# Tiles 5 to 9 ahead of the own rows, rotations on GpSimd, four output map steps between the powers

## The chip, the cores and the metric

The kernel runs on the 8 cores of one Trainium2 chip. The metric is the device time of the slowest core in microseconds (us); the median of three runs before the change is 542.54 us (541.99 to 542.83). Engines are named as the profile names them: PE is TensorE (PEld its weight loads), DVE is VectorE, ACT is ScalarE, POOL is GpSimd, SP is the queue that issues nearly all transfers. A measurement of this kernel can tell about 0.2%, 1.1 us, from no change.

## What is computed

One block of a hybrid encoder over 2048 positions of width 1024, cut to what matters here:

```python
h = modulate(rms_norm(x, g_norm_mix), sh1, sc1)      # sh, sc, gt from silu(c) @ w_ada + b_ada
u, p = split(h @ w_in)                               # 512 channels each
y = gelu(s5_mixer(u, ...))                           # 32 groups, complex diagonal state of 64
val, gate = split(y @ w_glu + b_glu)
y_pool = multiscale_pool(p, w_pool, b_pool, pool_scale)   # trailing windows 2, 4, 8, 16
x = x + gt1 * (concat(val * sigmoid(gate), y_pool) @ w_out)
h = modulate(rms_norm(x, g_norm_ffn), sh2, sc2)
v, g = split(h @ w_up)
x = x + gt2 * ((silu(causal_dwconv(g)) * v) @ w_down)
return rms_norm(x, g_norm_final)
```

The state follows `x_t = Lambda_bar * x_{t-1} + B_bar u_t`, and the mixer's output is `Re(C x_t) + D u_t`. All is float32; products go as three products of high and low halves.

## The kernel before

Each core computes 256 positions and has no word from the others: it forms `u` for the whole past (16 tiles of 128 positions, `u_tile`), sums the past into one state, and then works on its own rows (the 256 positions and 24 ahead of them, `own_...`).

Nothing is scheduled by a program. Each engine's list is written out by hand, and semaphores couple the lists. Around the change the order is this.

- **Tiles.** For tile n SP loads `x_raw`, ACT casts it (`x_high`, L449) and squares it (`squares`, L456), DVE takes the lower half (`x_low`, L929), PE multiplies: 16 products of the high half (L1438, L1439), then 8 of the low half (L1445). In their midst stand `sum_rows` (L1385) and `sum_column` (L1392) for the norm, which `rows_out` on ACT (L466) feeds. `u_out` (L955) scales the result on DVE. PE's tile n waits for the `u_out` whose bank it reuses.
- **Own rows.** Their squares (`own_squares`), sums (`own_norm`, `own_spread`), scaling (`own_scaled`, L556) and halves (`own_high`, `own_low`) are interleaved with tiles 5 to 9. `pool_in` on PE (L1332 to L1334, 96 products) follows tile 9.
- **Input maps.** `in_step` on DVE builds `it` from `b_in`: each of the 8 steps is two products (L1028, L1031) and a sum (L1040). SP issues `b_in` when `own_scaled` is done, and the load of tile 9 behind it.
- **Powers.** In 16 rounds DVE builds tables of powers (`powers_parts`, `powers_sum`; L1006, L1009, L1014; three buffers `t_buf`), PE turns them (`flip_powers`, L1497) between the products of tiles 10 to 15, and ACT copies them to `e`. The dictionary `behind` hangs `x_low`, `u_out` and the norm's steps behind given rounds.
- **Chunk sums.** PE multiplies `u` by `e` (L1536); DVE multiplies the result out of PSUM (L1166, L1167, 64 pairs at most 0.29 us each) and `st_red` counts them. SP then loads `mod_raw`, parts of `w_ada`.
- **Output maps.** `cl` is built from `c_in`, 9 steps. POOL makes steps 0 to 3 (`channel_map`, L767 to L780), clears `t_mat` (L800) and makes step 8 (L754 to L756); DVE makes steps 4 to 7 (`out_maps`). POOL goes on with the pooling sums (L811 to L817).
- **Behind the maps.** PE's `response` (L1586) multiplies `it` by `cl`; ACT copies the result to `kern`; DVE adds the diagonal (`diagonal_in`, L1195); SP then issues 32 transfers that lay shifted copies of `kern` into `t_mat` (L419) and behind them the units of the GLU weights (`w_raw`, L345). DVE's `rotations` (L1147 to L1152, five levels) build `s_cos` and `s_sin`, with which the states are turned, scanned and turned back: `turn`, the scan, `back` (L1603). `y_within` (L1565) takes `t_mat`, `y_from_state` (L1569) the states (`x_ready`). SP's `load_mac(8)` waits until four of `mac_sums` (L1342) are done, and the 32 transfers stand behind it.
- **GLU and pooling.** ACT casts the unit (`unit_high`, L505), POOL makes the lower half (`unit_low`, L750). PE multiplies `pt` by `w_pool` (L1649) when the pooling sums are done.

## Time and profile before

| | us |
|---|---|
| median of three runs | 542.54 |
| the profiled execution | 541.91 |
| its span, core 1, the slowest | 540.3 |
| spans of all cores | 528.0 to 540.3 |
| PE, DVE, ACT, POOL busy, core 1 | 472.7, 347.2, 218.8, 84.3 |

The profile is that of core 1. PE is busy for 87% of the span. From about 347 us on PE is busy nearly without a break to 522 us. Times below are us from the start of the span.

### The profile page before, as it was taken

How to read it: one execution, taken by the hardware profiler on the slowest of the kernel's cores; microseconds unless marked ns; L12 is line 12 of the kernel's file. 1: busy time of each engine (PE TensorE's matmuls, PEld its weight loads, DVE VectorE, ACT ScalarE, POOL GpSimd, SP SyncE). 2: the span in 40 equal slices, each digit the busy share in tenths (PEclk: the TensorE clock that was granted, in tenths of full speed). 3: DMA queues.
4: the chain of work that ended last, by engine and by line, in shares of the span. 5: the costliest groups of instructions: out<-in, count | busy, mean ns of one | idle time of the engine just before them, and what ended most of it. 6: DMA issues, size and time to landing. Idle time of an engine off the chain costs nothing.

```text
span 540.3 us, 10309 instructions; the slowest of 8 cores (528.0 to 540.3 us)
## 1 busy us (share of the span) xinstructions
PE 472.7 (87%) x3510; PEld 400.7 (74%) x3510; DVE 347.2 (64%) x731; ACT 218.8 (40%) x363; POOL 84.3 (16%) x85
## 2 busy tenths in 40 slices
PE   3699989569999897497969985799999999999994
PEld 0266747349777883276739775799999999999993
DVE  4877366589689799960300128777878766776753
ACT  1452554731565132113622443453443444444443
POOL 2000000000000698403663670000000000000000
PEclk9879999979999998868888996899999999999995
DMA  8996531221210819537786841187777666665502
GB/s 211 307 333 204 175 118 40 54 86 58 75 44 7 191 47 281 158 60 204 265 235 235 292 136 39 47 273 235 232 266 240 196 195 192 193 179 176 158 2 78
DMA packets 28579, 87.97 MB, mean 163 GB/s; under 512 B 6832, under 2 KB 7984, under 8 KB 28016
## 3 DMA queue, kind: packets, MB, share of 16 engines
q1 hardware_dynamic: 27952, 86.79, 53.0%
q8 instruction: 29, 0.48, 0.3%
q10 hardware_dynamic: 576, 0.52, 0.3%
q14 instruction: 22, 0.18, 0.1%
HBM read 82.98 MB, written 1.05 MB: 155 GB/s over the span
## 4 chain that ended last, share of the span: by engine, by line
PE 67%; DVE 13%; issue 5%; DMA 5%; SPq 4%; ACT 4%; DVEq 1%; ACTq 0%
PE bank L1737 12%; PE bank L1332 10%; PE bank L1334 10%; PE bank L1333 10%; PE bank L1438 4%; SPq L419 4%; PE bank L1439 4%; PE bank L1445 3%; PE bank L1536 3%; PE bank L1342 2%; DMA mod_raw<-w_adr 2%; PE bank L1385 2%; DMA x_raw<-xu 1%; DMA w_raw<-units 1%; PE bank L1413 1%
## 5 line engine op out<-in xcount | busy, mean ns | idle before, releaser
L505 ACT CAST w_h<-w_raw 128x1024 fp32r<-128x1024 f32 x82 | 84.8, 1048 | 67.9 <-PE bank L1334 50.0
L1332 PE MATMUL bank<-h_h,w_h 128*128 128x258 f32 (+1 forms) x352 | 100.3, 285 | 8.6 <-DVE h_l L1276 8.6
L1334 PE MATMUL bank<-h_h,w_l 128*128 128x258 f32 (+1 forms) x352 | 99.7, 283 | 0.0
L1333 PE MATMUL bank<-h_l,w_h 128*128 128x258 f32 (+1 forms) x352 | 99.7, 283 | 0.0
L1020 DVE TENSOR_TENSOR w_l<-w_raw,w_h 128x1024 fp32r<-128x1024 f32 x66 | 79.8, 1222 | 21.0 <-ACT w_h L505 20.9
L1332 PEld LDWEIGHTS bank<-h_h,w_h 128*128 128x128 f32 x352 | 67.4, 191 | 9.4 <-issue 9.4
L1333 PEld LDWEIGHTS bank<-h_l,w_h 128*128 128x128 f32 x352 | 67.5, 192 | 0.0
L1334 PEld LDWEIGHTS bank<-h_h,w_l 128*128 128x128 f32 x352 | 67.2, 191 | 0.0
L1438 PE MATMUL bank<-wu_h,x_h 128*128 128x512 f32 x120 | 52.4, 437 | 10.2 <-ACT x_h L449 10.2
L1737 PE MATMUL bank<-hid_h,w_h 128*128 128x256 f32 x176 | 50.5, 287 | 2.4 <-DVE w_l L1020 2.4
L1737 PE MATMUL bank<-hid_h,w_l 128*128 128x256 f32 x176 | 50.5, 287 | 0.0
L1737 PE MATMUL bank<-hid_l,w_h 128*128 128x256 f32 x176 | 50.4, 287 | 0.0
L1439 PE MATMUL bank<-wu_l,x_h 128*128 128x512 f32 x120 | 47.9, 400 | 0.0
L750 POOL TENSOR_TENSOR w_l<-w_raw,w_h 128x1024 fp32r<-128x1024 f32 x16 | 37.8, 2374 | 42.1 <-ACT w_h L505 42.1
L1438 PEld LDWEIGHTS bank<-wu_h,x_h 128*128 128x128 f32 x120 | 23.0, 191 | 20.2 <-issue 16.9
L1737 PEld LDWEIGHTS bank<-hid_h,w_h 128*128 128x128 f32 x176 | 34.5, 196 | 2.6 <-issue 2.6
L1737 PEld LDWEIGHTS bank<-hid_l,w_h 128*128 128x128 f32 x176 | 34.4, 196 | 0.0
L1737 PEld LDWEIGHTS bank<-hid_h,w_l 128*128 128x128 f32 x176 | 34.4, 195 | 0.0
L1445 PE MATMUL bank<-wu_h,x_l 128*128 128x512 f32 x120 | 31.8, 400 | 1.4 <-DVE x_l L929 1.4
L767 POOL TENSOR_TENSOR cl<-c_in,x 128x512 f32<-128x512 f32 x4 | 4.2, 1055 | 175.3 <-PE bank L1497 175.3
L1445 PEld LDWEIGHTS bank<-wu_h,x_l 128*128 128x128 f32 x120 | 21.9, 188 | 6.8 <-issue 2.5
L1439 PEld LDWEIGHTS bank<-wu_l,x_h 128*128 128x128 f32 x120 | 23.1, 192 | 3.2
(317 smaller groups left out, 920.3 us busy)
## 6 DMA issues: line engine op xcount, KB each, us to landing
w_raw<-units SPq DMA_DIRECT2D x82, 512.0 KB, 4.8
mod_raw<-w_adr SPq DMA_DIRECT2D x24, 512.0 KB, 10.2
ada<-w_adr SPq DMA_DIRECT2D x16, 512.0 KB, 10.9
x_raw<-xu SPq DMA_DIRECT2D x16, 512.0 KB, 6.1
mod_raw<-w_ada SPq DMA_DIRECT2D x8, 512.0 KB, 5.8
x_own<-xo SPq DMA_DIRECT2D x2, 1120.0 KB, 9.3
...
```

Of the source, the lines that this page charges most:

```text
L419: sp.dma_start(tm[s * H:(s + 1) * H, gs, s * H:], kern[rows, :, 0:P - s * H]).then_inc(ld_tm[q], 16)
L505: A.copy(wh[u % NH][:], raw[u % NR][:]).then_inc(ring_hi, 1)
L750: TT(wl[u % NH][:], raw[u % NR][:], wh[u % NH][:].bitcast(F32), ALU.subtract).then_inc(ring_lo_p, 1)
L1020: TT(wl[u % NH][:], raw[u % NR][:], wh[u % NH][:].bitcast(F32), ALU.subtract).then_inc(ring_lo_d, 1)
L1332: T.matmul(out, sh, mh, start=first, stop=False)
L1333: T.matmul(out, sh, ml, start=False, stop=False)
L1334: return T.matmul(out, sl, mh, start=False, stop=last)
L1438: T.matmul(o, xh[n % 2][:, k], wuh[:, k], start=k == 0, stop=False)
L1439: T.matmul(o, xh[n % 2][:, k], wul[:, k], start=False, stop=False)
L1445: last = T.matmul(o, xl[n % 2][:, k], wuh[:, k], start=False, stop=k == KD - 1)
L1536: last = T.matmul(ps[r % 4][:, g % 4 * P:(g % 4 + 1) * P], ee[:, h, g, :], us[:, h, g, :], start=h == 0, stop=h == 1)
L1737: last = T.matmul(o, s[u % NH][:, ks], m[j % 2][:], start=j == 0 and k % 2 == 0 and n == 0, stop=j == NF - 1 and n == 2, skip_group_check= ...
```

## The change

Seven things are edited.

1. **Loads.** SP loads tile 9 ahead of its wait for `own_full` and of `b_in`. Behind tile 11 it waits for `pool_in` and loads `c_in0`, a second copy of the output map's input, at 195.75 KiB.
2. **Tiles ahead of own rows.** On ACT the high half and squares of tile 8 come ahead of `own_scaled` of the first half. On DVE `x_low(8)` moves up by two places. On PE `bias_spread`, `own_norm` and `own_spread` move by a few products.
3. **Four output map steps between the powers.** DVE makes steps 0 to 3 of `cl` (`early_map`) behind rounds 4, 6, 7 and 8; `t_buf2` lies elsewhere since its place is `cl`'s. The small `diagonal` goes behind round 15.
4. **GpSimd.** POOL starts with `rotations` when the last round is turned and the last tile multiplied, makes step 8 of `cl`, and then waits for both halves of the states (`x_ready` 2) ahead of the pooling sums, since its tiles lie over DVE's.
5. **DVE behind the chunk sums** makes steps 4 to 7 as before and has no rotations left; `diagonal_in` follows.
6. **ACT** clears `t_mat` (one instruction of 128x4096) behind the last round.
7. **PE behind the states** takes `response` first, then `state_columns`, `turn`, and four of `mac_sums`; `back(0)` ahead of the other four; `back(1)` behind `y_within(1)`, ahead of everything that takes states.

The core of the diff:

```diff
@@ SP
         load_x(8)
+        load_x(9)
         sp.wait_ge(own_full, KD)
...
-        for n in range(9, NTILE):
+        for n in range(10, NTILE):
             load_x(n)
+            if n == 11:
+                sp.wait_ge(p_mm, 4)
+                for i in range(2):
+                    sp.dma_start(c_in0[i][:], I["ssm"][:, 2 + i]).then_inc(ld_c0, 16)
@@ ACT
+            if r == 12:
+                act.wait_ge(cl_first, CH - CL_DVE)
...
+            if n == 8:
+                own_scaled(range(4))
+                own_high(0)
             for r in ROUNDS.get(n - 1, ()):
                 e_copy(r)
             rows_out(n)
...
                 unit_high(1)
-                own_scaled(range(4))
             if n == 8:
-                own_high(0)
                 own_scaled(range(4, KD))
...
         e_copy(15)
+        act.wait_ge(u_mm, NTILE)
+        A.activation(tm[:].rearrange("p g n -> p (g n)"), ones[:, 0:1].to_broadcast([P, G * P]), ACT.Copy, scale=0.0).then_inc(tm_zero, 1)
@@ POOL
-        for tau in range(CH - CL_DVE):
-            out_step(tau)
-        pool.wait_ge(u_mm, NTILE)
-        Q.memset(tm[:], 0.0).then_inc(tm_zero, 1)
-        out_step(CH)
-        pool.wait_ge(cl_ready, CH + 1 - CL_DVE)
+        pool.wait_ge(t_flip, 16)
+        pool.wait_ge(sq_row, NTILE)
+        pool.wait_ge(u_mm, NTILE)
+        Q.tensor_copy(ec[:, :, 0], cs[:, DOUBLE[0]])
+        L(Q.tensor_copy(es[:, :, 0], sn[:, DOUBLE[0]]))
+        for lev in range(len(DOUBLE)):
+            rotations(lev, turn_tmp)
...
+        pool.wait_ge(x_ready, 2)
         pool.wait_ge(pt_ready, 1)
@@ DVE
         unit_low(0)
+        x_low(8)
         unit_low(1)
         own_low(0)
-        x_low(8)
+        own_low(1)
         unit_low(2)
         unit_low(3)
-        own_low(1)
...
-        behind = {1: [(x_low, 11)], 3: [(x_low, 12)], 5: [(window_start, 8, 12)], 6: [(window_end, 8, 12, 4), (u_out, 8), (x_low, 13)],
+        behind = {1: [(x_low, 11)], 3: [(x_low, 12)], 4: [(early_map, 0)], 5: [(window_start, 8, 12)],
+                  6: [(window_end, 8, 12, 4), (u_out, 8), (x_low, 13), (early_map, 1)],
...
         out_maps()
-        diagonal()
-        dve.wait_ge(t_ready, 16)
-        V.tensor_copy(ec[:, :, 0], cs[:, DOUBLE[0]])
-        L(V.tensor_copy(es[:, :, 0], sn[:, DOUBLE[0]]))
-        for lev in range(len(DOUBLE)):
-            rotations(lev, turn_tmp)
-            if lev == DIAG_LEVEL:
-                diagonal_in()
+        dve.wait_ge(rot_ready, 2)
         V.memset(decay[:, :, 0:1], 0.0)
         V.tensor_copy(decay[:, :, 1:], rad8[:].unsqueeze(2).to_broadcast([P, G, NST]))
+        diagonal_in()
@@ PE
             if n == 5:
-                between[3], between[KD + 2] = [(bias_rows,)], [(bias_spread,)]
+                between[3], between[7] = [(bias_rows,)], [(bias_spread,)]
             if n == 6:
-                between[4] = [(own_spread,)]
+                between[1], between[5] = [(own_norm,)], [(own_spread,)]
...
-            if n == 5:
-                own_norm()
```

How the instructions stand, first ACT around tile 8 (`x_h_86` before and `x_h_88` after are tile 8's high half). Before:

```order
L505 CAST w_h_179<-w_raw_175 128x1024 [waits ld_raw1]
L556 ACTIVATE own_f<-own_f,b_51,a_50 128x280 [waits own_raw]
L556 ACTIVATE own_f<-own_f,b_51,a_50 128x280 x3
L449 CAST x_h_86<-x_raw_84 128x1024 [waits ld_x0,u_mm]
L456 ACTIVATE sq_x_67<-x_raw_84 128x512 [waits sq_mm]
L456 ACTIVATE sq_x_68<-x_raw_84 128x512 [waits sq_mm]
L466 COPY sum_row_65<-bank 128x136 [waits sq_mm,sq_row]
L560 CAST hp_h<-own_f 128x1120 [waits own_full]
```

After:

```order
L511 CAST w_h_181<-w_raw_177 128x1024 [waits ld_raw1]
L455 CAST x_h_88<-x_raw_86 128x1024 [waits ld_x0,u_mm]
L462 ACTIVATE sq_x_67<-x_raw_86 128x512 [waits sq_mm]
L462 ACTIVATE sq_x_68<-x_raw_86 128x512 [waits sq_mm]
L564 ACTIVATE own_f<-own_f,b_51,a_50 128x280 [waits own_raw]
L564 ACTIVATE own_f<-own_f,b_51,a_50 128x280 x3
L568 CAST hp_h<-own_f 128x1120 [waits own_full]
L472 COPY sum_row_65<-bank 128x136 [waits sq_mm,sq_row]
```

Tile 8's cast and squares now stand ahead of the first half of the own rows, and the copy of its sums (`sum_row`, 128x136) behind it.

DVE between rounds 4 and 5 of the powers (`c_in_81` and `c_in_82` are the new `c_in0`), after the change; before it the sum of round 4 is followed directly by the next round's product:

```order
L1002 TENSOR_TENSOR t_buf_121<-tbase,lc 128x2x224 [waits t_flip]
L1005 TENSOR_TENSOR t_tmp_123<-tbase_64,ls 128x448 [waits t_ready]
L1010 TENSOR_TENSOR t_buf_120<-t_buf_120,t_tmp_122 128x2x224 [waits chain_v]
L1024 TENSOR_TENSOR cl<-c_in_81,x_76 128x32x16 [waits ld_c0]
L1027 TENSOR_TENSOR cl<-c_in_82,y_77 128x32x16
L1024 TENSOR_TENSOR cl<-c_in_81,x_76 128x32x16
L1027 TENSOR_TENSOR cl<-c_in_82,y_77 128x32x16
L1036 TENSOR_TENSOR cl<-cl 128x32x16 [waits chain_v]
L1002 TENSOR_TENSOR t_buf_119<-tbase,lc 128x2x224 [waits t_flip]
L1005 TENSOR_TENSOR t_tmp_122<-tbase_64,ls 128x448 [waits t_ready]
L1010 TENSOR_TENSOR t_buf_121<-t_buf_121,t_tmp_123 128x2x224 [waits chain_v]
```

Five instructions of 128x512 stand in the gap; three more such stand behind round 6 and behind round 7, and one behind round 8.

PE behind the states' products (`i_mat,ut`). Before:

```order
L1579 MATMUL bank<-i_mat,ut 32x128 x31
L1594 MATMUL bank<-ident,z_rows 128x128 [waits zt_ev]
L1594 MATMUL bank<-ident,z_rows 128x128 x3
L1594 MATMUL bank<-ident,z_rows 128x128 [waits zt_ev]
L1594 MATMUL bank<-ident,z_rows 128x128 x3
L1342 MATMUL bank<-mod_raw_186,c_columns 32x512 [waits ld_mac0]
```

After:

```order
L1557 MATMUL bank<-i_mat,ut 32x128 x31
L1564 MATMUL bank<-cl,it 32x128 [waits cl_first,cl_rest]
L1564 MATMUL bank<-cl,it 32x128 x31
L1572 MATMUL bank<-ident,z_rows 128x128 [waits zt_ev]
L1572 MATMUL bank<-ident,z_rows 128x128 x3
L1572 MATMUL bank<-ident,z_rows 128x128 [waits zt_ev]
L1572 MATMUL bank<-ident,z_rows 128x128 x3
L1577 MATMUL bank<-z_copy,swap 128x512 [waits zs_ready] x2
L1322 MATMUL bank<-mod_raw_188,c_columns 32x512 [waits ld_mac0]
L1322 MATMUL bank<-mod_raw_188,c_columns 32x512
```

`response` (`cl,it`) has moved from behind `mac_sums` and `turn` to the front, and the first of `mac_sums` now stands behind `turn` (`z_copy,swap`).

## Rows read from the trace of the kernel before

**Rows 1.** The page: its chain of work that ended last, by line.

```profile
PE bank L1737 12%; PE bank L1332 10%; PE bank L1334 10%; PE bank L1333 10%; PE bank L1438 4%; SPq L419 4%; PE bank L1439 4%; PE bank L1445 3%; PE bank L1536 3%; PE bank L1342 2%; DMA mod_raw<-w_adr 2%; PE bank L1385 2%; DMA x_raw<-xu 1%; DMA w_raw<-units 1%; PE bank L1413 1%
```

**Rows 2.** Windows: stretch, PE, PEld, DVE, ACT, POOL busy (x), PEclk, DMA share, GB/s.

```profile
120.00:181.00 61.00, 59.94 (x418) 49.52 (x416) 51.67 (x101) 26.72 (x61) 0.91 (x1) 1.00 0.25 68
```

**Rows 3.** Timeline of PE, tile 9: start, length, engine, line, [idle before <- releaser].

```profile
112.99 0.76 PE L1438 MATMUL bank<-wu_h,x_h 128*128 128x512 f32 x1 [7.70 <-ACT x_h L449]
113.56 0.63 PE L1439 MATMUL bank<-wu_l,x_h 128*128 128x512 f32 x1
...
119.16 1.99 PE L1445 MATMUL bank<-wu_h,x_l 128*128 128x512 f32 x8
```

**Rows 4.** Timeline of SP's queue: the transfers into b_in.

```profile
102.64 0.80 SPq L390 DMA_DIRECT2D b_in<-ssm  x2
```

**Rows 5.** Timeline of DVE: the first input map, and the lower half of tile 9.

```profile
110.43 0.69 DVE L1028 TENSOR_TENSOR it<-b_in,x 128x512 f32<-128x512 f32 x1 [1.65 <-DMA b_in<-ssm]
...
117.72 1.22 DVE L929 TENSOR_TENSOR x_l<-x_raw,x_h 128x1024 fp32r<-128x1024 f32 x1
```

**Rows 6.** Windows of the powers, from behind round 4 to round 15.

```profile
147.90:152.40 4.50, 4.50 (x38) 3.42 (x36) 2.04 (x5) 2.75 (x7) 0.00 (x0) 1.00 0.18 73
152.40:177.90 25.50, 25.50 (x173) 20.09 (x172) 24.09 (x48) 13.56 (x32) 0.00 (x0) 1.00 0.18 51
```

**Rows 7.** Timeline of PE: the chunk sums behind tile 15.

```profile
181.45 14.53 PE L1536 MATMUL bank<-u,e 128*128 128x128 f32 x128 [1.51 <-DVE u L955]
```

**Rows 8.** Timeline of POOL: output maps, their last step, first and last of pooling.

```profile
180.09 1.06 POOL L767 TENSOR_TENSOR cl<-c_in,x 128x512 f32<-128x512 f32 x1 [175.26 <-PE bank L1497]
...
184.15 1.27 POOL L780 TENSOR_TENSOR cl<-cl 128x512 f32<-128x512 f32 x1
...
196.59 0.61 POOL L754 TENSOR_TENSOR cl<-c_in,x 128x256 f32<-128x256 f32 x1
...
202.13 0.79 POOL L811 TENSOR_TENSOR pool_sum<-pt 128x279 f32<-128x279 f32 x1 [0.27 <-POOL cl L756]
...
222.33 0.76 POOL L817 TENSOR_TENSOR pt<-pool_sum,pt 128x258 f32<-128x258 f32 x1
```

**Rows 9.** Timeline of DVE: its output maps, and the last states.

```profile
199.57 0.68 DVE L1028 TENSOR_TENSOR cl<-c_in,x 128x512 f32<-128x512 f32 x1
200.17 1.11 DVE L1031 TENSOR_TENSOR c_map_tmp<-c_in,y 128x512 f32<-128x512 f32 x1
...
208.22 1.75 DVE L1040 TENSOR_TENSOR cl<-cl,c_map_tmp 128x512 f32<-128x512 f32 x2
...
242.61 0.69 DVE L1248 TENSOR_TENSOR states<-states,z_other 128x512 f32<-128x512 f32 x1
```

**Rows 10.** Windows: DVE's output maps.

```profile
199.60:210.00 10.40, 6.90 (x100) 5.56 (x100) 10.40 (x15) 6.14 (x12) 8.64 (x11) 1.00 0.88 234
```

**Rows 11.** Timeline of SP's queue behind the chunk sums.

```profile
199.36 17.08 SPq L357 DMA_DIRECT2D mod_raw<-w_adr  x9
222.58 21.26 SPq L419 DMA_DIRECT2D t_mat<-kern  x32
```

**Rows 12.** Timeline of PE from turn to the pooling products.

```profile
215.97 1.98 PE L1599 MATMUL bank<-z_copy,swap 128*128 128x512 f32 x4
217.89 1.95 PE L1586 MATMUL bank<-cl,it 128*32 128x128 f32 x64
219.66 2.54 PE L1342 MATMUL bank<-mod_raw,c_columns 128*32 128x512 f32 x16
229.08 1.89 PE L1565 MATMUL bank<-t_mat,ut 128*33 128x128 f32 x8 [6.88 <-DMA t_mat<-kern]
...
240.58 1.13 PE L1603 MATMUL bank<-scanned,swap 128*128 128x512 f32 x2
...
259.44 2.91 PE L1649 MATMUL bank<-pt,w_pool 128*128 128x258 f32 x6
```

**Rows 13.** Timeline of ACT: the first weight half behind the 32 transfers.

```profile
251.03 1.04 ACT L505 CAST w_h<-w_raw 128x1024 fp32r<-128x1024 f32 x1 [9.29 <-DMA w_raw<-units]
```

More of the change, by code:

```diff
@@ L161, in build @@
     c_in = [at(f"c_in{i}", 33.125 + 2 * i, [P, G, H]) for i in range(2)]
+    c_in0 = [at(f"c_in0{i}", 195.75 + 2 * i, [P, G, H]) for i in range(2)]
     ut = at("ut", 15, [P, G, NC])
@@ L1608, in _ @@
             states(r)
[L1609 to L1614 removed]
+        pe.wait_ge(cl_first, CH - CL_DVE)
         pe.wait_ge(cl_rest, CL_DVE)
```

148 lines of the change are left out of this document (63 added, 85 removed).

## Prediction

> **What bounds the kernel now.** I read the chain that ended last first, by line [rows 1]: PE's products lead it, but 4% are SP's 32 issues at L419, 21.3 us in one piece. The timelines then give three stretches. In the first, up to 121 us, PE waits for data: 7.70 us ahead of tile 9, whose cast waits for its load [rows 3]. In the second, 121 to 181, PE is busy for 59.94 of 61 us [rows 2]; whatever moves its start moves its end, as long as DVE keeps up. In the third, 181 to 262, the path is: chunk sums, DVE's maps, `response`, the diagonal, the 32 transfers, the units' loads queued behind them, ACT's first weight half at 251.03 after 9.29 us of waiting [rows 7, 9, 11 to 13]. From there on loads and PE follow at their distances, and behind 347 PE is full. So the change is worth what it does to the start of `pool_in` (120.99 now), to the powers, and to the first of the 32 transfers (222.58).
>
> **First stretch: tiles ahead of the own rows.** Tile 8 starts as soon as tile 7 is done, and tile 9's load no longer stands behind `own_full`. That alone doesn't move `pool_in`, for tile 9's second half needs `x_low(9)`, and DVE does that 7.3 us after its first input map, 110.43 to 117.72 [rows 5]; nothing in that piece is edited. The first map waits for `b_in`, issued at 102.64, used at 110.43, 7.8 us later [rows 4, 5]. `b_in` waits for `own_scaled`, and on ACT that now ends about 2.9 us sooner: its second half used to wait behind the sums of tile 8. So `b_in` is issued at 99.7. With the same 7.8 us `x_low(9)` ends at 116.0 instead of 118.9. PE has by then finished the 16 first products and idles 6 to 7 us. The pause of 7.70 us was followed by a PE at the lower of its two clocks: products 0.43 us apart, where the eight at 119.16 took 1.99 in all [rows 3]. At the low clock the last eight take 3.4 and `pool_in` starts at 119.4: gain 1.6. The gain is 3.1 if the clock stays up, and 4.8 if DVE, which waited 1.65 for `b_in` [rows 5], doesn't wait for it either; it is 0 at worst, should `b_in` land no sooner. Before, two tiles of x were in flight beside it, now one; I take 2.5, nearer to the low end, as the long pause is nearer to the row with 7.70 than to none. `bias_spread` a little earlier and `own_norm` behind two products of tile 6 cancel: 0. `c_in0` between the loads of tiles 11 and 12 issues that of tile 12 about 6 us later; by a landing like `b_in`'s it is there within a us of its use: 0, at worst +1.
>
> **Second stretch: four map steps between the powers.** Added to DVE are 12 instructions of 128x512. Such instructions start 0.60 us apart when alone, as the first two of [rows 9]: 7.2 us. The four instructions of `diagonal` are smaller, between 0 and 2.4 by that row; I take 1.0, together 8.2. Behind round 4 there is room: between 147.9 and 152.4 DVE is busy for 2.04 of 4.5 us, so 2.4 are hidden. From 152.4 to 177.9 it is busy for 24.09 of 25.5 us, in a row but for gaps of 0.1 between dependent steps [rows 6]: no room. The remaining 5.8 us push the sums of rounds 7 to 9, which PE's turns use within about 1 us of their end, and finally `u_out(15)`, for which the chunk sums already wait 1.51 us [rows 7]. So the chunk sums start 5.8 later: +5.8. Lower bound +4 (should PE's own late finish open gaps on DVE), upper +7.2. ACT's clearing of `t_mat` falls into its pause ahead of 196 us: 0.
>
> **Third stretch, in the times of the old trace, both shifts left out.** POOL starts the rotations where it started the maps, 180.09, or 178.8 relative to the chunk sums. A product of 128x512 takes 1.06, a sum 1.27, a product of 128x256 0.61 [rows 8]; on that line 0.39, 0.27 and 0.22 for the smaller ones. A level has four products and two sums, 6.4 products' worth: 6.8 + 3.9 + 2.5 + 1.7 + 1.4 = 16.3, with two copies and ten links between dependent steps, which I estimate at 0.15 each (the step at 202.13 came 0.27 behind its predecessor), 18.2. Upper bound: 32 instructions at the 0.8 us that the 26 of pooling need from 202.13 to 223.09 [rows 8], 25.6. Rotations end at 197.0, the last map step (6 instructions, 4.8 us) at 201.8. The chunk products on DVE read PSUM and were as short beside POOL's maps as they can be; I charge nothing there.
>
> DVE's maps start at 199.57. They took 10.4 us instead of 7.2, with POOL busy for 8.64 of them [rows 9, 10]: 0.37 us lost per us of POOL. Now POOL is beside them for 2.2 us: they end at 199.57 + 7.2 + 0.8 = 207.6 instead of 209.97. If the rotations take 25.6 the overlap is as before and they end at 210.
>
> The Trainium skill (SBUF — State Buffer, section "SBUF: two separate sides") says that a DVE operation with two SBUF inputs and a GpSimd operation share a port pair as an exclusive lock, so that the other fully blocks. By that the old maps would have ended at 215.4, and the trace says 209.97, so the rule overstates it here; by that the new ones would end 1.4 us later than I say and the sum be -1.9 instead of -2.7.
>
> PE then: `response` 1.95, eight transposes as the eight products at 229.08, 1.9, `turn` 1.98, four of `mac_sums` 2.54 [rows 12]: 207.6 + 8.4 = 216.0. SP can't be earlier than its ninth `mod_raw` load, which ended at 216.44 since it needs those sums [rows 11], and the loads are paced by DMA. So the first of the 32 goes out at 216.6 instead of 222.58: gain 6.0; `kern_done` comes at about 213 (`response`, the transposes that ACT's `zs` copies wait for, four copies and the sum, some 5.5 us behind the maps) and is no longer what SP waits for. Range of the gain: 3.7 (maps end at 210) to 6.5. DVE's rotations, 11 us under POOL's load, are gone from ahead of the scan, and this is cover, not gain: SP's queue is late next.
>
> What could eat it: `pooled`. The pooling sums wait for `x_ready` 2. Before that stand, on PE, the last four `mac_sums`, two `y_within` (the first 6.5 us after the first of the 32 [rows 11, 12], so at 224 with a us for the loads ahead in the queue), `part_cols`, `back(1)` at 230, then DVE: 232.6. 26 instructions without DVE beside them: 18.9 by my estimate (20.96 less the contended part) to 20.96; `pooled` at 251.5 to 253.6. PE's pooling products, at 259.44 [rows 12], move to 253.4. So it is just hidden: 0 to +0.5.
>
> **Sum.** -2.5 + 5.8 - 6.0 = -2.7. The profiled execution took 541.91, 0.6 below the median of 542.54: 539.2 for it, 539.8 for the median.
>
> **Rivals.**
>
> *The front gives more* (537.5): PE's clock stays up and DVE finds `b_in` landed, first stretch -4.8, sum -5.0. For it: one tile less in flight beside `b_in`. Against: 6 us of pause on PE.
>
> *No net change* (541.9): rotations take 25.6 us, DVE's maps end at 210, the gain of the third stretch is 3.7; or the first stretch gives nothing. For it: POOL on such strided tiles is not in this trace. Against: its 128x512 maps ran at 1.06 beside DVE's PSUM work.
>
> *Slower* (545): `y_within(0)` now stands ahead of `back(1)`, and everything on POOL behind `x_ready` 2. Before, `x_ready` 2 came at 243.3, 20.7 us behind the first of the 32 [rows 9, 11]. If it keeps that distance, `pooled` is at 237.3 + 18.9 = 256.2 and costs 2.8. If the first eight transfers also land behind the four late `mod_raw` loads, 13 us after the first issue instead of 6.5, `x_ready` 2 is at 239.1, `pooled` at 258 and costs 4.6 or, with contention of the unit halves, 5: total +2.5. It turns slower by more than 0.2% from `pooled` at 257.2 on. For it: `mod_raw` loads 5 to 8 are now issued 3 us later, right ahead of the 32. Against: `back(1)` stood 11.5 us behind `y_within(0)` [rows 12] and now stands 6.
>
> *The change doesn't do what it says*, that DVE waits for `rot_ready`: that needs rotations of over 28 us; 3 in 100, in the second rival.
>
> **How the numbers follow.** The forecast 0.42, the front gives more 0.20, no net change 0.20, slower 0.18. A measurement tells 0.2%, 1.1 us, from no change. Faster 0.62, same 0.20, slower 0.18. The forecast's own range is 538.0 to 541.4; the range over the cases is 536.0 to 544.0, which leaves out the ends of the first and the last rival.
>
> **What would show it.** First stretch: `pool_in` starts at 117 to 119.5, with an idle of some 6 us on PE in tile 9, ended by DVE's `x_low`. Second: chunk sums at 184 to 186, DVE without gaps from round 6 on, PE waiting for DVE in rounds 7 to 9. Third: from the start of the chunk sums to the first of the 32, 41.1 us before, now 35; rotations under 19 us; `pooled` less than 1 us late. Wrong would be: DVE with room between 152 and 178; SP's first of 32 released by `kern_done`; PE waiting for POOL at the pooling products for more than 2 us; or a changed distance between ACT's first weight half and the end.

## The result, and the profile after

The changed kernel took 543.51 us (median of 20 runs, 540.13 the fastest), the kernel before, run beside it, 541.30 (median of 20). The ratio is 1.0051, with a 95% interval of 1.0035 to 1.0067: slower by some 2.8 us (2.2 between the two medians as they stand). The prediction said 539.8, 2.7 us faster, with a range of 538.0 to 541.4. The one execution that was profiled took 542.37, its slowest core is core 7 (before: core 1).

I followed both kernels through six marks, on all eight cores. The table gives the mean of the cores, worked out from the first rows of the instructions named; I use its columns for every kernel below.

| kernel | `pool_in` starts | to the chunk sums | to the first of the 32 `t_mat` transfers | to ScalarE's first `w_h` | to the pooling products | to the first product of `hid_h` | ratio to before |
|---|---|---|---|---|---|---|---|
| before | 120.4 | 60.5 | 41.3 | 26.5 | 9.0 | 84.8 | 1 |
| after | 116.2 | 66.1 | 37.4 | 27.1 | 10.0 | 85.9 | 1.0051 |

So the front gave 4.2 us and the third stretch 3.9 up to the first transfer; the powers took 5.6 back, and the three columns behind the transfers 2.7 in all. Up to the first product of `hid_h` that is nothing in the mean of the cores (342.7 after, 342.4 before) and +1.6 on the latest core (349.1 for 347.5). The 2.8 us are more than this one pair of profiles holds, as a profile is one execution of each kernel.

**Front.** PE of the slowest core after, in tile 9:

```profile
110.03 0.39 PE L1419 MATMUL bank<-wu_l,x_h 128*128 128x512 f32 x1
114.88 3.75 PE L1425 MATMUL bank<-wu_h,x_l 128*128 128x512 f32 x8 [4.46 <-DVE x_l L925]
118.43 0.43 PE L1312 MATMUL bank<-hp_h,w_h 128*128 128x280 f32 x1
```

SP and DVE in the same place:

```profile
100.57 0.80 SPq L392 DMA_DIRECT2D b_in<-ssm  x2
...
106.23 0.69 DVE L1024 TENSOR_TENSOR it<-b_in,x 128x512 f32<-128x512 f32 x1 [0.47 <-DMA b_in<-ssm]
...
113.52 1.21 DVE L925 TENSOR_TENSOR x_l<-x_raw,x_h 128x1024 fp32r<-128x1024 f32 x1
```

Against [rows 3] the pause of 7.70 us ahead of tile 9 has become one of 4.46 behind its sixteenth product, ended by `x_low`, and the last eight products take 3.75 instead of 1.99: the granted clock from 114.88 to 118.40 is 0.50, the lower level, as I had reckoned. `b_in` is issued 2.1 sooner than in [rows 4], is there after 5.7 us instead of 7.8, and `x_low` runs 4.2 sooner than in [rows 5].

**Powers.** Windows of the stretch, of its part behind round 4, and of the rest (stretch, then PE, PEld, DVE, ACT, POOL busy, PEclk, DMA share, GB/s), and the rows of PE with a wait:

```profile
118.40:184.80 66.40, 60.39 (x413) 49.22 (x411) 56.89 (x113) 28.06 (x62) 1.71 (x8) 0.99 0.25 65
147.20:151.40 4.20, 4.20 (x35) 3.15 (x35) 4.10 (x9) 1.79 (x5) 0.00 (x0) 1.00 0.00 0
151.40:181.20 29.80, 26.07 (x172) 19.76 (x172) 28.37 (x58) 13.98 (x33) 0.00 (x0) 1.00 0.18 48
```

```profile
159.20 0.63 PE L1477 MATMUL bank<-ident,t_buf 128*128 128x128 f32 x4 [0.86 <-DVE t_buf L1010]
163.26 0.63 PE L1477 MATMUL bank<-ident,t_buf 128*128 128x128 f32 x4 [1.59 <-DVE t_buf L1010]
166.14 0.63 PE L1477 MATMUL bank<-ident,t_buf 128*128 128x128 f32 x4 [1.09 <-DVE t_buf L1010]
184.87 1.40 PE L1514 MATMUL bank<-u,e 128*128 128x128 f32 x5 [2.35 <-DVE u L951]
```

The room behind round 4 of [rows 6] is filled (4.10 of 4.20), DVE is busy for 28.37 of the 29.80 us behind it, PE waits for its sums in the rounds 6 to 9 and most of all ahead of the chunk sums, 2.35 for the 1.51 of [rows 7]. The `diagonal` stands right ahead of the statistics that the last `u_out` needs:

```profile
179.06 1.16 DVE L1010 TENSOR_TENSOR t_buf<-t_buf,t_tmp 128x448 f32<-128x448 f32 x2
180.13 0.26 DVE L1076 TENSOR_TENSOR eye<-ident 128x16 f32<-128x16 f32 x2
180.49 0.17 DVE L1078 TENSOR_TENSOR eye<-eye,eye 128x16 f32<-128x16 f32 x1
180.77 0.29 DVE L1079 TENSOR_TENSOR d_diag<-eye,cols 128x128 f32<-128x128 f32 x1
181.23 0.17 DVE L867 TENSOR_SCALAR stat<-sum_row 128x2 f32<-128x2 f32 x1 [0.17 <-DVE d_diag L1079]
```

**Behind the chunk sums' start there was something that I hadn't looked for.** The windows of PE's first 4 us of chunk sums, core 7 and then core 5 of the same execution:

```profile
184.90:188.90 4.00, 4.00 (x21) 4.00 (x22) 0.27 (x3) 2.06 (x1) 3.43 (x12) 0.58 1.00 219
```

```profile
179.70:183.70 4.00, 4.00 (x36) 4.00 (x37) 1.92 (x17) 2.03 (x1) 3.43 (x12) 1.00 1.02 221
```

Both cores had waited 2.35 us. Core 5 went on at the full granted clock, core 7 at 0.58, the 1.2 GHz level for most of it, and did 21 products for 36. From the start of the chunk sums to the first transposition of `it` it took 18.81 us on core 7 and 17.18 on core 5 (16.90 before, on all eight cores). Three of eight cores did so in this execution, among them the two latest.

**Third stretch.** PE, and SP's queue, of the slowest core after:

```profile
210.00 1.95 PE L1557 MATMUL bank<-i_mat,ut 128*32 128x128 f32 x64 [0.46 <-ACT i_mat L649]
212.49 1.69 PE L1564 MATMUL bank<-cl,it 128*32 128x128 f32 x50 [0.54 <-DVE cl L1036]
215.18 0.64 PE L1564 MATMUL bank<-cl,it 128*32 128x128 f32 x14 [0.99 <-issue]
215.74 1.09 PE L1572 MATMUL bank<-ident,z_rows 128*128 128x128 f32 x8
217.22 1.96 PE L1577 MATMUL bank<-z_copy,swap 128*128 128x512 f32 x4 [0.38 <-ACT z_copy L655]
219.11 1.92 PE L1322 MATMUL bank<-mod_raw,c_columns 128*32 128x512 f32 x16
222.84 1.10 PE L1581 MATMUL bank<-scanned,swap 128*128 128x512 f32 x2 [1.80 <-DVE scanned L1222]
223.86 1.95 PE L1322 MATMUL bank<-mod_raw,c_columns 128*32 128x512 f32 x8
226.94 1.05 PE L1322 MATMUL bank<-mod_raw,c_columns 128*32 128x512 f32 x4 [1.14 <-DMA mod_raw<-w_adr]
229.59 1.92 PE L1322 MATMUL bank<-mod_raw,c_columns 128*32 128x512 f32 x4 [1.59 <-DMA mod_raw<-w_adr]
233.28 3.26 PE L1543 MATMUL bank<-t_mat,ut 128*33 128x128 f32 x16 [1.77 <-DMA t_mat<-kern]
```

```profile
204.69 18.50 SPq L358 DMA_DIRECT2D mod_raw<-w_adr  x9
223.34 21.63 SPq L425 DMA_DIRECT2D t_mat<-kern  x32
```

The ninth `mod_raw` load is what holds the first transfer, as foretold. The sums that it waits for end at 219.11 + 1.92 = 221.03, yet its issue ends only at 223.19 (204.69 + 18.50): the last four loads are now released within 2 us of each other, and one issue alone takes 1.5 us. SP again, a narrower window:

```profile
220.67 1.51 SPq L358 DMA_DIRECT2D mod_raw<-w_adr  x1
```

Then, `response` stops for 0.99 us behind its 50th product with nothing that it waits for ("issue"), a row that [rows 12] doesn't have; on the eight cores the stop is 0 to 1.99 us. And `y_within(0)` comes 9.9 us behind the first transfer, not 6.5 [rows 11, 12]. The sums 4 to 7 stand ahead of it and now wait for their loads, but they end at 231.51, and what it waits for then (1.77) is the eighth of the 32 transfers: that lands 9.8 us behind the first one's issue, 6.4 before. The four late `mod_raw` loads now go out right ahead of the 32; on all eight cores `y_within(0)` starts within 0.2 us of that landing, 8.7 to 11.2 us behind the first issue. The third rival of the prediction had this, with 13.

At the end of the stretch, GpSimd after; then PE of core 3 (its pooling products), which has the longest of these waits:

```profile
258.02 0.73 POOL L813 TENSOR_TENSOR pt<-pool_sum,pt 128x258 f32<-128x258 f32 x1
258.71 4.69 POOL L761 TENSOR_TENSOR w_l<-w_raw,w_h 128x1024 fp32r<-128x1024 f32 x2
```

```profile
257.24 1.20 PE L1623 MATMUL bank<-pt,w_pool 128*128 128x258 f32 x2 [3.77 <-POOL pt L813]
```

Four of eight cores wait there for GpSimd, 1.28 to 3.77 us; before none did. On the others, core 7 among them, ScalarE's gelus are as late, and the sums are just hidden. On all of them GpSimd's first lower half of a unit starts only behind the sums, at 258.71 here, with the upper half at 250.91:

```profile
250.91 1.04 ACT L511 CAST w_h<-w_raw 128x1024 fp32r<-128x1024 f32 x1 [9.23 <-DMA w_raw<-units]
```

### The profile page after: what moved, and what is told of

Its sections match the earlier page's. It is cut to its first block, busy times and chain, and to the rows that moved or that the text cites. A ratio compares the mean times of both kernels' runs of the same rounds, so it can differ in the third digit from the quotient of the medians.

```text
span 540.8 us, 10317 instructions; the slowest of 8 cores (527.5 to 540.8 us)
## 1 busy us (share of the span) xinstructions
PE 472.6 (87%) x3510; PEld 400.4 (74%) x3510; DVE 337.3 (62%) x711; ACT 222.3 (41%) x364; POOL 81.1 (15%) x104
## 4 chain that ended last, share of the span: by engine, by line
PE 67%; DVE 9%; DMA 8%; SPq 6%; issue 5%; ACT 4%; DVEq 0%; ACTq 0%
PE bank L1711 12%; PE bank L1312 11%; PE bank L1314 11%; PE bank L1313 10%; SPq L425 4%; PE bank L1418 4%; DMA x_raw<-xu 3%; PE bank L1514 3%; PE bank L1419 3%; PE bank L1425 3%; PE bank L1322 2%; DMA mod_raw<-w_adr 2%; DMA w_raw<-units 2%; PE bank L1365 1%; DMA b_in<-ssm 1%
## 5 line engine op out<-in xcount | busy, mean ns | idle before, releaser
L511 ACT CAST w_h<-w_raw 128x1024 fp32r<-128x1024 f32 x82 | 84.8, 1048 | 68.7 <-PE bank L1314 50.2
L761 POOL TENSOR_TENSOR w_l<-w_raw,w_h 128x1024 fp32r<-128x1024 f32 x16 | 37.9, 2376 | 12.9 <-ACT w_h L511 12.8
L1425 PE MATMUL bank<-wu_h,x_l 128*128 128x512 f32 x120 | 33.3, 416 | 4.5 <-DVE x_l L925 4.5
L1425 PEld LDWEIGHTS bank<-wu_h,x_l 128*128 128x128 f32 x120 | 23.1, 197 | 10.0 <-issue 5.3
L925 DVE TENSOR_TENSOR x_l<-x_raw,x_h 128x1024 fp32r<-128x1024 f32 x16 | 19.6, 1223 | 11.6 <-ACT x_h L455 10.8
```

Source lines behind the costliest of these rows:

```text
L511: A.copy(wh[u % NH][:], raw[u % NR][:]).then_inc(ring_hi, 1)
L761: TT(wl[u % NH][:], raw[u % NR][:], wh[u % NH][:].bitcast(F32), ALU.subtract).then_inc(ring_lo_p, 1)
L925: TT(xl[n % 2][:], xraw[n % 2][:], xh[n % 2][:].bitcast(F32), ALU.subtract).then_inc(x_lo, 1)
L1425: last = T.matmul(o, xl[n % 2][:, k], wuh[:, k], start=False, stop=k == KD - 1)
```

## Experiments

Each was timed in five rounds beside the kernel before; the ratio is always to that kernel. The questions: does the gain of the front reach the end (e1); what do the map steps and the `diagonal` cost (e2, e6, e10); what gave the third stretch's gain back: GpSimd's late sums (e3, e12), the queue (e5, e8, e9) or the order on PE (e4, e7, e11).

### The front alone: e1_tiles_first

On the kernel before, the core of it:

```diff
+        load_x(9)
+
         sp.wait_ge(own_full, KD)
...
-        for n in range(9, NTILE):
+        for n in range(10, NTILE):
...
+            if n == 8:
+                own_scaled(range(4))
+                own_high(0)
             for r in ROUNDS.get(n - 1, ()):
```

> The kernel before with the first stretch's edits alone (load of tile 9 ahead of the wait for the own rows, own scaling on ACT ahead of tile 8's sums, the order of the lower halves on DVE, the places of bias_spread and own_norm). Theory A, that the changed kernel lost by its four map steps and by what follows the transfers: pool_in starts 3 to 5 us earlier (about 116 as the mean of the cores, 120.4 before), powers and third stretch keep their lengths (60.5 and 41.2), the time falls by 3 to 4.5 us, ratio 0.992 to 0.995. Theory B, that the shift of the front does not reach the end since the loads behind it don't come sooner: pool_in as in A, ratio 0.998 to 1.002.

| kernel | `pool_in` | to chunk sums | to first of 32 | to `w_h` | to pooling | to `hid_h` | ratio |
|---|---|---|---|---|---|---|---|
| e1 | 117.5 | 61.0 | 41.3 | 26.6 | 8.8 | 85.1 | 0.9959 (0.9939 to 0.9979) |

540.17 for 542.81. `pool_in` is 2.9 sooner and every distance behind it is what it was within 0.5. That is theory A, a little short of both its ranges (3 to 5 us, 0.992 to 0.995), and theory B is out: the shift reaches the end. The mean start of `pool_in` in the thirteen profiles with this front lies between 116.2 and 118.2, 117.0 in their mean; the changed kernel's own 116.2 was one of the two lowest, so its 4.2 overstate the front and 3.4 is the better figure.

### The map steps left out: e2_no_early_maps

```diff
-                  7: [(u_out, 9), (early_map, 2)], 8: [(u_out, 10), (early_map, 3)], 9: [(x_low, 14), (u_out, 11)], 11: [(window_start, 12, 14)],
+                  7: [(u_out, 9)], 8: [(u_out, 10)], 9: [(x_low, 14), (u_out, 11)], 11: [(window_start, 12, 14)],
```

(and steps 0 and 1 likewise; on GpSimd `+ Q.memset(cl[:, :, 0:CH - CL_DVE, :], 0.0).then_inc(cl_first, CH - CL_DVE)`.) Four maps are zero here, so this kernel and e10 do not compute the block's output; they only price the steps.

> The changed kernel with the computation of output maps 0 to 3 left out: the four map steps between the powers are gone, one memset on GpSimd at the start of the powers stands in for their data. All waits stay. Theory A: powers stretch back to 60.5 to 61 (66.1 in the changed kernel), time 5 to 6 us below the changed kernel, ratio to before 0.993 to 0.996. Theory C, that the stretch grew by something else too (the diagonal, or ScalarE's clearing of t_mat): powers stretch 62.5 or more, ratio 0.998 or more. If the ratio is over 1.0 with the powers at 60.5, the third stretch itself is a loss.

| kernel | `pool_in` | to chunk sums | to first of 32 | to `w_h` | to pooling | to `hid_h` | ratio |
|---|---|---|---|---|---|---|---|
| e2 | 118.2 | 62.3 | 40.1 | 27.4 | 9.8 | 86.4 | 0.9990 (0.9958 to 1.0021) |

Neither theory A nor C as put: the stretch is 62.3, between the two, and the ratio is higher than A allows. Without its four map steps the changed kernel is only level with the one before, although its front is 2 to 3 us better. In this profile the powers are still 1.8 us longer, and from the chunk sums to `hid_h` it takes 163.7 us for the 161.6 before. That is one execution, 3.7 us above the median of this kernel; e10 below puts the question better. The first transfer comes at 40.1 here, as all eight cores run the chunk sums at the lower clock (18.8 us to the transposition of `it`, behind a wait of 2.6 to 2.7 us), and `response` stops for 1.8 to 3.2 us on all of them. PE of its core 6:

```profile
209.87 1.69 PE L1567 MATMUL bank<-cl,it 128*32 128x128 f32 x50 [0.38 <-DVE cl L1039]
213.91 0.95 PE L1567 MATMUL bank<-cl,it 128*32 128x128 f32 x14 [2.35 <-issue]
```

### GpSimd's sums early: e3_pool_no_wait

```diff
-        pool.wait_ge(x_ready, 2)
+        pool.wait_ge(cl_last, 1)
```

> The changed kernel with the pooling sums on GpSimd started right behind its last map step, as before the change, instead of behind x_ready 2. Theory A, that the lateness of GpSimd (sums end 258.75, first lower half of a unit 258.71, where ScalarE has the first upper half at 251) costs time behind the transfers: lower halves start within 2 us of ScalarE's, the distance from ScalarE's first w_h to the pooling products falls from 10.1 to 8.5 to 9, the time falls by 1 to 3 us against the changed kernel, ratio to before 0.999 to 1.003. Rival D: GpSimd's sums now lie beside the scans on VectorE and delay x_ready 2 by what they gave: no change against the changed kernel, ratio 1.004 to 1.007.

| kernel | `pool_in` | to chunk sums | to first of 32 | to `w_h` | to pooling | to `hid_h` | ratio |
|---|---|---|---|---|---|---|---|
| e3 | 117.7 | 66.3 | 39.8 | 26.8 | 9.0 | 85.2 | 1.0049 (1.0027 to 1.0071) |

Rival D by the time, no change, but not by its way, the scans. The trace shows what happened instead. Behind the transfers all comes right (9.0 and 85.2, nearly as before the change: 1.7 us won). But the sums now lie beside VectorE's maps, which end 29.3 us behind the start of the chunk sums instead of 27.0 (28.8 for 26.7 on the cores whose clock stayed up), and the first transfer is 2.4 later. The windows of the maps, here and in the changed kernel:

```profile
205.50:215.50 10.00, 5.98 (x95) 4.79 (x93) 10.00 (x15) 5.44 (x10) 8.23 (x12) 1.00 0.83 233
```

```profile
204.50:212.30 7.80, 5.95 (x95) 4.76 (x93) 7.80 (x13) 5.06 (x10) 1.22 (x1) 1.00 0.77 253
```

With GpSimd busy for 8.23 us beside them the twelve instructions take 10.0, against 7.2 alone: 0.34 us lost for each us of GpSimd, close to the 0.37 of the prediction.

### The transfers ahead of the late loads: e5_tmat_first

```diff
-        for n in range(9):
+        for n in range(NMAC):
             load_mac(n)
...
+        for n in range(NMAC, 9):
+            load_mac(n)
         sp.wait_ge(isb_mm, 8)
```

> The changed kernel with the 32 t_mat transfers issued ahead of the loads 5 to 8 of mod_raw, which now stand behind them. Theory E, that these four loads hold the transfers: from the start of the chunk sums to the first of the 32 31 to 33 us (37.4 as the mean now), y_within(0) 5 us earlier; but mac_sums 4 to 7, part_cols and the units' loads stand behind them, so ScalarE's first w_h comes 0 to 4 us earlier, time -0 to -3 us against the changed kernel (ratio to before 0.999 to 1.005). Rival F, that this stretch is bound by the bytes its transfers move, in whatever order: first of the 32 as in E, but first w_h and time within 0.7 us of the changed kernel.

| kernel | `pool_in` | to chunk sums | to first of 32 | to `w_h` | to pooling | to `hid_h` | ratio |
|---|---|---|---|---|---|---|---|
| e5 | 117.6 | 66.6 | 35.0 | 38.5 | 17.5 | 86.5 | 1.0325 (1.0289 to 1.0360) |

The first transfer goes out at 35.0, so the loads do hold it, but by 2.4 us and not by the 4 to 6 of E and F. Neither foresaw that the time rises by 15 us over the changed kernel (18 over the one before): I had overlooked that PE executes sums 4 to 7 ahead of `y_within(0)`. PE and SP of the slowest core:

```profile
225.44 1.05 PE L1324 MATMUL bank<-mod_raw,c_columns 128*32 128x512 f32 x4
247.38 1.92 PE L1324 MATMUL bank<-mod_raw,c_columns 128*32 128x512 f32 x4 [20.89 <-DMA mod_raw<-w_adr]
```

```profile
220.59 20.66 SPq L425 DMA_DIRECT2D t_mat<-kern  x32
241.34 2.07 SPq L358 DMA_DIRECT2D mod_raw<-w_adr  x4
```

The loads that PE wants next stand behind 32 issues of 20.66 us. It is the changed kernel's wait of 1.14 and 1.59 us, made so large that it now ends last ahead of `y_within(0)`: what PE executes in order must be queued in that order.

### The diagonal late: e6_diagonal_late

```diff
-                  12: [(window_end, 12, 14, 5), (x_low, 15), (u_out, 12)], 13: [(u_out, 13)], 15: [(diagonal,)]}
+                  12: [(window_end, 12, 14, 5), (x_low, 15), (u_out, 12)], 13: [(u_out, 13)]}
...
         u_out(15)
+        diagonal()
         dve.wait_ge(it_ready, CH)
```

> The changed kernel with diagonal() moved from behind round 15 to behind u_out(15), where VectorE waits some 4 us for the first chunk sum. Theory G, that these five instructions (180.13 to 181.2) stand on the path to the chunk sums and lengthen PE's wait ahead of them from 1.5 to 2.35 us, and that with the longer wait PE runs the first sums at its lower clock (second half of the chunk stretch 18.8 instead of 17.2 us on the slowest cores): powers stretch 65 instead of 66.1 to 66.4, all cores at 17.2 or less from the chunk sums to the transposes of it, time 1 to 2.7 us below the changed kernel, ratio to before 1.000 to 1.003. Rival: only the 1.1 us of the instructions themselves, or nothing since something else is as late; the clock falls all the same: ratio 1.003 to 1.006.

| kernel | `pool_in` | to chunk sums | to first of 32 | to `w_h` | to pooling | to `hid_h` | ratio |
|---|---|---|---|---|---|---|---|
| e6 | 116.6 | 64.7 | 37.6 | 26.8 | 10.4 | 86.2 | 1.0023 (1.0004 to 1.0042) |

Theory G, as the trace shows it. The wait ahead of the chunk sums is 1.2 to 1.3 us, all eight cores take 17.2 us from there to the transposition of `it`, and the time falls by 0.28 points, 1.5 us; 1.4 of it is the column of the powers, and as the two intervals are 0.2 points to each side and overlap, the clock's share can't be read from the times. Counted over the profiles: with PE having waited 2.2 to 2.7 us, 27 of 40 cores (the changed kernel, e2, e3, e4, e5) ran the first chunk sums at the lower clock; with 1.1 to 1.6 us, none of 72 (before, e1, e6 to e12).

### The sums first on PE: e4_sums_first

```diff
+        mac_sums(range(0, 4))
         pe.wait_ge(cl_first, CH - CL_DVE)
...
         turn(1)
-        mac_sums(range(0, 4))
```

> The changed kernel with mac_sums 0 to 3 on PE back ahead of response, where they stood before the change. Theory H, that PE's idle time ahead of response and the place in the program make response stall (0.4 to 3.6 us of issue behind its 50th product) and that the first of the 32 transfers waits for the ninth mod_raw load, which waits for these four sums: the stall is under 0.5 us, the first of the 32 at 34 to 36 us behind the chunk sums (37.4 and 39.8 in the two profiles), time 1 to 3 us below the changed kernel. Rival: the sums have to wait for their loads (until 31 us behind the chunk sums, as before the change), so response comes 3 to 4 us later and the first of the 32 waits for kern_done at 38 or more: time equal to the changed kernel or up to 2 us above.

| kernel | `pool_in` | to chunk sums | to first of 32 | to `w_h` | to pooling | to `hid_h` | ratio |
|---|---|---|---|---|---|---|---|
| e4 | 116.5 | 66.3 | 38.9 | 25.8 | 8.8 | 85.6 | 1.0047 (1.0028 to 1.0065) |

The rival, as to the first transfer (38.9) and the time (as the changed kernel). As to the stop theory H was right: with the sums ahead of it `response` stops on no core. But it starts 33.0 us behind the chunk sums instead of 27.1, as PE waits for the sums' loads ahead of it.

### The third stretch without maps moved: e7_response_first

On e1:

```diff
         state_columns(1)
-        mac_sums(range(0, 4))
         turn(0)
...
             response(r)
-        mac_sums(range(4, 8))
+        mac_sums(range(0, 8))
...
-    DIAG_LEVEL = 3
+    DIAG_LEVEL = 2
```

(and `diagonal()` behind `u_out(15)`, as in e6.)

> The kernel before with the first stretch's edits (as e1) and the third stretch's gain without the early maps: diagonal() in VectorE's wait ahead of the chunk sums, response on PE right behind VectorE's maps and ahead of mac_sums 0 to 3, diagonal_in behind the third level of rotations. Maps and rotations stay on their engines. If the order of PE, and not the place of the maps, holds the transfers: first of the 32 at 35.5 to 37 us behind the chunk sums (41.3), and if this reaches the end, time 2 to 4 us below e1 (ratio to before 0.989 to 0.993). Rival: x_ready 2, which VectorE's rotations set, or the weights' landing holds what follows: first of the 32 earlier, time within 1 us of e1 (0.994 to 0.998).

| kernel | `pool_in` | to chunk sums | to first of 32 | to `w_h` | to pooling | to `hid_h` | ratio |
|---|---|---|---|---|---|---|---|
| e7 | 116.4 | 60.8 | 36.0 | 26.0 | 8.8 | 84.8 | 0.9850 (0.9825 to 0.9875) |

533.59 for 541.92, the best of all kernels here: 1.5% faster than before, 2% faster than the changed kernel. The gain at the first transfer, 5.3 us against e1, arrives whole and 0.9 more, so the time beats the 2 to 4 us that I had expected. The three edits (PE's order, the place of `diagonal()`, that of `diagonal_in`) are not told apart. The rival fails: `x_ready` 2 isn't what holds, though maps and rotations stand where they stood. PE and SP of its slowest core:

```profile
205.59 1.97 PE L1600 MATMUL bank<-z_copy,swap 128*128 128x512 f32 x4
207.67 1.96 PE L1587 MATMUL bank<-cl,it 128*32 128x128 f32 x64
209.41 2.76 PE L1345 MATMUL bank<-mod_raw,c_columns 128*32 128x512 f32 x16
```

```profile
197.17 16.66 SPq L357 DMA_DIRECT2D mod_raw<-w_adr  x9
215.22 20.81 SPq L421 DMA_DIRECT2D t_mat<-kern  x32
```

`turn` has been done while VectorE finished its maps, `response` follows them at once, and the four sums behind it find their loads landed.

### The weights ahead of the transfers: e8_units_first, and both: e9_both

e8 on e1, e9 on e7:

```diff
+        sp.wait_ge(isb_mm, 8)
+        sp.wait_ge(kern_mm, 2)
+        for u in range(U_GLU, U_GLU + NR):
+            load_unit(u)
         sp.wait_ge(tm_zero, 1)
```

> The kernel before with the first stretch's edits (as e1), and the four w_raw loads of units 4 to 7 issued as soon as their place is free (kern_mm), ahead of the 32 t_mat transfers instead of behind them. Theory I, that behind the transfers the path runs over ScalarE's wait of 9 us for the first of these loads, with y_gelu queued behind it: ScalarE's first w_h comes by 230 to 243 and waits for nothing, pooling products 3 to 6 us earlier against the chunk sums than the 76.6 of e1, time 2 to 5 us below e1. Rival: the first eight transfers land 4 to 6 us later behind 2 MB of weights, y_within(0) and with it x_ready 2 slip, time equal to e1 or above.

> The edits of e7_response_first and of e8_units_first together: first stretch's edits, diagonal() in VectorE's wait, response ahead of mac_sums 0 to 3, and the four w_raw loads of units 4 to 7 ahead of the 32 t_mat transfers. If both act on the same wait of ScalarE for w_raw, the gain is not the sum: e8's place ahead of the transfers takes the wait away whether they start at 36 or at 41, and then y_within and x_ready 2 set the pooling products; ratio to before 0.979 to 0.986. If they add up: 0.977 or less. Rival: with response early, kern_mm, the ninth mod_raw load and the weights meet in the queue and the first of the 32 slips by 2 us or more: 0.985 to 0.990.

| kernel | `pool_in` | to chunk sums | to first of 32 | to `w_h` | to pooling | to `hid_h` | ratio |
|---|---|---|---|---|---|---|---|
| e8 | 116.8 | 60.8 | 41.3 | 19.9 | 12.7 | 83.8 | 0.9880 (0.9858 to 0.9903) |
| e9 | 116.2 | 60.9 | 37.9 | 26.9 | 12.7 | 84.1 | 0.9949 (0.9927 to 0.9972) |

Theory I for e8: 534.86, 0.8 points below e1, though the pooling products come only 2.7 us sooner against the chunk sums, not 3 to 6. ScalarE finds its weights landed, and on the slowest core PE waits for nothing from there to the pooling products. The two don't add up: e9 is slower than either, beyond what its rival gave. In e8 the issue of the weights takes 2.3 of the 7.2 us in which SP waits for `kern_done` anyway (slowest core); in e9 they go out right behind the late `mod_raw` loads and ahead of transfers that could have started. PE of its slowest core:

```profile
219.78 3.85 PE L1345 MATMUL bank<-mod_raw,c_columns 128*32 128x512 f32 x8 [1.10 <-DMA mod_raw<-w_adr]
234.12 1.89 PE L1566 MATMUL bank<-t_mat,ut 128*33 128x128 f32 x8 [10.49 <-DMA t_mat<-kern]
```

`y_within(0)` comes 14.8 us behind the first transfer, 8.3 in e7.

### No maps and the diagonal late: e10_no_maps_diag_late

The edits of e2 and e6 together.

> The changed kernel with the computation of output maps 0 to 3 left out as in e2, and diagonal() behind u_out(15) as in e6. From pool_in to the chunk sums the four profiles give 66.1 (changed), 64.7 (diagonal late), 62.3 (no maps). If the two terms add up: 60.5 to 61.0, as before the change, and no core with the low clock in the chunk sums; ratio to before 0.990 to 0.995. If something else in the powers, such as the clearing of t_mat on ScalarE or the third t_buf, costs too: 61.5 or more.

| kernel | `pool_in` | to chunk sums | to first of 32 | to `w_h` | to pooling | to `hid_h` | ratio |
|---|---|---|---|---|---|---|---|
| e10 | 116.9 | 61.2 | 37.9 | 26.8 | 11.2 | 86.2 | 0.9963 (0.9943 to 0.9983) |

61.2, just above the 60.5 to 61.0 that I gave if the terms add up. The new front alone has 60.8 to 61.0 (e1, e7, e8, e9; 60.5 before), so next to nothing else in the powers is left to explain. The map steps cost 3.5 (64.7 less 61.2) to 3.8 us (66.1 less 62.3), the `diagonal` 1.1 to 1.4. The ratio falls short of what I expected and equals e1's: with the maps for nothing and the `diagonal` late, the changed third stretch is worth no more than the old one.

### Turn first, and the sums behind the maps: e11_turn_first, e12_pool_behind_maps

e11 on e6, and e12 on e11:

```diff
+        state_columns(0)
+        state_columns(1)
+        turn(0)
+        turn(1)
         pe.wait_ge(cl_first, CH - CL_DVE)
         pe.wait_ge(cl_rest, CL_DVE)
         for r in range(8):
             response(r)
-        state_columns(0)
-        state_columns(1)
-        turn(0)
-        turn(1)
```

```diff
-        pool.wait_ge(x_ready, 2)
+        pool.wait_ge(cl_last, 1)
+        pool.wait_ge(cl_rest, CL_DVE)
```

> The changed kernel with diagonal() late (as e6) and, on PE, state_columns and turn ahead of response, where they stood before the change and where PE waits for the last maps anyway. Theory J, that the changed order of PE costs the third stretch about 4 us (transposes, ScalarE's copies and turn behind response instead of in PE's wait): turn starts at 26 to 27 us behind the chunk sums (32.3 in e6), mac_sums 0 to 3 at 29.5 to 31 (34.1), first of the 32 at 35 to 36.5 (37.6), time 1 to 3 us below e6, ratio to before 0.997 to 1.001. Rival K: the ninth mod_raw load or the sums' own loads hold the first of the 32 as before: 37 or more, ratio 1.001 to 1.004.

> As e11_turn_first, and the pooling sums on GpSimd start behind VectorE's last map (cl_rest) instead of behind x_ready 2 (13 to 25 us earlier). In e3 they started beside the maps, and these ended 2.3 us later. Theory: maps end at 27.5 as in e6, sums are done long before the first w_h, lower halves start within 2 us of ScalarE's; first w_h to pooling products 8.5 to 9 us (10.1), time 0.5 to 2.5 us below e11. Rival: the sums slow the scans on VectorE, so back and y_within slip, time equal to e11 or above.

| kernel | `pool_in` | to chunk sums | to first of 32 | to `w_h` | to pooling | to `hid_h` | ratio |
|---|---|---|---|---|---|---|---|
| e11 | 117.7 | 65.4 | 35.1 | 27.5 | 10.8 | 86.2 | 0.9975 (0.9949 to 1.0001) |
| e12 | 116.7 | 65.1 | 35.1 | 27.2 | 8.7 | 85.3 | 0.9940 (0.9910 to 0.9971) |

Both as their theories say, but that in e11 the sums start a little later than the 31 foreseen. In e11 `turn` starts 26.9 us behind the chunk sums (32.3 in e6), the sums at 31.3 (34.1), the first transfer at 35.1 (37.6): 0.5 points below e6. e12 is 0.35 points below e11, where the two intervals overlap. In e12 the maps keep their end at 27.5, and GpSimd is idle when the first upper half comes:

```profile
230.76 0.73 POOL L814 TENSOR_TENSOR pt<-pool_sum,pt 128x258 f32<-128x258 f32 x1
248.22 4.66 POOL L761 TENSOR_TENSOR w_l<-w_raw,w_h 128x1024 fp32r<-128x1024 f32 x2 [16.73 <-ACT w_h L511]
```

From the changed kernel to e12, three edits of order, no work added or taken, are worth 1.1 points, 6 us. It still stays 0.9 points above e7, which left maps and rotations where they were and has nearly the same order on PE: the move wins e12 0.9 us at the first transfer (35.1 for 36.0) and costs it 4.3 in the powers (65.1 for 60.8).

## Why the prediction was wrong, point by point

**First stretch, -2.5: right in kind, a little small.** `b_in` was issued at 100.57 (I said 99.7), used 5.7 us later and not 7.8, the eight products took 3.75 (3.4). 2.9 in e1, 3.4 over thirteen profiles, and e1 shows that it reaches the end.

**Second stretch, +5.8: the size was right (5.6 measured), its parts were not.** Twelve map instructions cost 3.5 to 3.8, not 4.8. Another 0.3 to 0.5 comes with the new front alone (60.8 to 61.0 for 60.5). I gave the `diagonal` 1.0 as one more load on a busy engine; it costs 1.1 to 1.4 since it stands ahead of the statistics for the last `u_out`, and moved by a few lines it costs nothing. What the sum lacked is that PE's longer wait there lets its clock fall: +1.6 us on three of eight cores in the changed kernel's profile, on five, five and six in those of e3, e4 and e5 that share this part. I had read exactly this behind the 7.70 of [rows 3] and did not ask it of the 1.51 of [rows 7] that my own term was about to lengthen.

**Third stretch, -6.0: this is the step that failed.** The rotations on GpSimd took 17.9 us (18.2 said), the maps end 27.0 us behind the start of the chunk sums (26.2 said), the gate is the ninth `mod_raw` load, as said. But the distance to the first transfer is 37.4 in the mean of the cores, not 35: 3.9 us gained for 6.0. On core 7, where it is 38.5, the 3.3 us above my 35.2 (216.6 less 181.4) are these: `response` starts 1.4 later (27.6 for 26.2), 0.8 of it the clock in the chunk sums, as the five cores that kept the full clock start it at 26.8 to 26.9; `response` to the end of the sums takes 8.5 for 8.4, a stop of 0.99 within it hidden by faster transposes (1.09 for 1.9) and sums (1.92 for 2.54), and up to 3.64 long on other cores (e5); and from the end of the sums to the first transfer it is 2.3 for 0.6, since I had taken the gap of the old trace, where the loads were released one by one. Beyond that I took the new order on PE as given: e11 shows that `turn` behind `response` costs 2.5 us at the first transfer, though PE stands idle for the maps just ahead of it. One sum in that part is added up wrongly as well: maps that end 1.4 us later make -1.3 of -2.7, not -1.9.

**That the gain at the first transfer goes on to the end: wrong in the changed kernel, right in e7.** Of 3.9 us, 2.3 are left at the pooling products and 1.2 at `hid_h` (161.6 less 160.4). So the term of -6.0 came to -1.2, 4.8 us short and by far the largest miss of the sum. With -3.4 and +5.6 for the other two stretches the terms make +1.0; the rest up to the measured +2.8 no profile here shows. The first 0.6 goes before GpSimd matters: the 32 issues take 21.9 us in the mean for 21.3, and `w_h` comes that much later. For the rest the step at fault is "`pooled` just hidden". I had the time itself nearly right (251.5 to 253.6 without the shifts; 258.7 less 3.4 is 255.3), and priced it only at the pooling products, where PE waits for GpSimd for more than 2 us on three cores, the sign of being wrong that I had named. What I left out is what stands behind the sums on GpSimd: the lower halves of units 4 to 7 start 8 us behind the upper halves, and the loads of units 8 to 10, which wait for them, go out at 261.15 on core 7. e12 takes the wait away and gets 2.1 us back at the pooling products and 0.9 behind them.

**Rivals.** "Slower" came, at +2.8 for my +2.5, but not by its mechanism alone: `x_ready` 2 did not keep its 20.7 us (17 on core 7), and the sums ended 1.9 us short of the 257.2 that I had set as the point of decision. Its first eight transfers did land late, at 9.8 us instead of 6.4 (it said 13). "The front gives more" came in part. The maps' cost, which I feared most, was the best-known term.

**Open** is why `response` stops behind its 50th product. Its place is the same on all cores that have it (50 products, in e7, e9, e11 and e12 36), and the stop is 0 to 3.6 us. It goes with the order on PE: in the four kernels in which sums 0 to 3 stand ahead of `response` (before, e1, e4, e8) no core of 32 has it, in the other ten 58 of 80 have one of 0.1 us or more. PE's idle time ahead of `response`, as theory H had it, is not needed: in e11 PE comes to it without a wait, and seven of eight cores stop. A full DMA share alone doesn't make it either: core 7 of the changed kernel stops for 0.99 us at a share of 1.03, core 1 for 0.90 at 0.61, and in e4 the share is 0.93 to 1.06 on all eight cores around the start of `response`. Core 7 of the changed kernel, then core 3 of e4:

```profile
212.00:216.00 4.00, 2.51 (x66) 2.08 (x67) 0.96 (x3) 0.59 (x1) 0.00 (x0) 1.00 1.03 415
```

```profile
221.38:225.38 4.00, 3.82 (x76) 3.06 (x76) 0.00 (x0) 0.35 (x1) 0.00 (x0) 1.00 0.95 367
```
